# Prologue products that wait only for what they read, tile 0's last values moved, and the second norm of the last stage cut into four parts

**Trace summary.** The page is one execution under the profiler, slowest core; times in us unless marked ns, Lnnn a source line. Parts: engine busy times, 40 slices in busy tenths (PEclk is TensorE's granted clock), DMA queues, the critical chain, the costliest instruction groups (busy, mean ns, idle before and its releaser), DMA issues.

```text
span 1811.3 us, 19144 instructions
## 1 busy us (share of the span) xinstructions
PE 1591.9 (88%) x6124; PEld 912.1 (50%) x6124; DVE 1199.4 (66%) x3235; ACT 288.2 (16%) x907; POOL 575.2 (32%) x516
## 2 busy tenths in 40 slices
PE   8999989988898899899978889799997787889776
PEld 3595545755454444467634444357654343434332
DVE  0214687756677766866686786678567777777765
ACT  0100121111112110211111111121111211111111
POOL 0000344323244322322224332232323443444441
PEclk9999989989899999999989899899998998999998
DMA  9888999999999999999999999999999999999995
GB/s 397 340 305 282 408 393 422 420 420 421 421 403 421 421 421 421 422 421 420 421 409 409 407 413 422 421 400 421 421 421 410 408 416 390 421 420 412 422 415 227
DMA packets 101412, 728.35 MB, mean 402 GB/s; under 512 B 11264, under 2 KB 11712, under 8 KB 13120
## 3 DMA queue, kind: packets, MB, share of 16 engines
q0 software_dynamic: 73728, 536.90, 72.0%
q1 hardware_dynamic: 25920, 185.87, 25.4%
q10 hardware_dynamic: 1664, 4.37, 0.6%
HBM read 726.05 MB, written 1.05 MB: 401 GB/s over the span
## 4 chain that ended last, share of the span: by engine, by line
DMA 47%; PE 32%; DVE 13%; issue 4%; ACT 2%; DVEq 1%; POOL 1%; POOLq 0%; ACTq 0%
DMA uv_sb<-in_peer_uv,ints 47%; PE banks L600 13%; PE banks L408 10%; DVE uv_sb L1075 6%; PE banks L419 4%; PE banks L566 2%; DVE banks L1108 2%; DVEq L824 1%; ACT diag_sb L765 1%; PE banks L532 1%; ACT small L755 1%; POOL uv_sb L379 1%; DVE x_sb L992 1%; DVE small L1096 1%; DVE small L1091 1%
## 5 line engine op out<-in xcount | busy, mean ns | idle before, releaser
L600 PE MATMUL banks<-uv_sb,diag_sb 128*128 128x512 f32 x1792 | 864.6, 638 | 173.9 <-ACT diag_sb L765 173.7
L379 POOL DMA_INDIRECT uv_sb<-in_peer_uv,ints x512 | 575.0, 1123 | 1207.7 <-PE banks L600 616.7
L1075 DVE CUSTOM_DVE_ANT_0 uv_sb<-uv_sb,x_sb 128x1024 f32<-128x1024 f32 x512 | 612.7, 1223 | 304.9 <-DMA uv_sb<-in_peer_uv,ints 294.0
L600 PEld LDWEIGHTS banks<-uv_sb,diag_sb 128*128 128x128 f32 x1792 | 356.5, 204 | 634.1 <-issue 419.5
L755 ACT ACTIVATE small<-small 128x4 f32<-128x4 f32 (+2 forms) x131 | 27.0, 206 | 1117.5 <-DVE small L1091 1117.5
L408 PE MATMUL banks<-w_ring,xT_sb 128*128 128x512 f32 x416 | 182.9, 593 | 0.0
L765 ACT ACTIVATE diag_sb<-const_sb,small 128x128 f32<-128x128 f32 x448 | 145.2, 391 | 30.2 <-DVE small L1096 29.5
L408 PEld LDWEIGHTS banks<-w_ring,xT_sb 128*128 128x128 f32 x416 | 77.8, 190 | 91.8 <-issue 91.8
L566 PEld LDWEIGHTS banks<-x1T_sb,w_ring 128*128 128x128 f32 x992 | 115.3, 192 | 13.9 <-issue 12.9
L566 PE MATMUL banks<-x1T_sb,w_ring 128*128 128x128 f32 x992 | 115.9, 275 | 0.7 <-ACT x1T_sb L634 0.7
L419 PEld LDWEIGHTS banks<-xT_sb,w_ring 128*128 128x128 f32 x832 | 94.6, 192 | 2.1 <-issue 1.9
(11 more groups left out here) (131 smaller groups left out, 1045.3 us busy)
## 6 DMA issues: line engine op xcount, KB each, us to landing
w_ring<-in_w SPq DMA_DIRECT2D x143, 1024.0 KB, 10.3
uv_sb<-in_w SPq DMA_DIRECT2D x33, 1024.0 KB, 7.0
uv_sb<-in_peer_uv,ints POOLq DMA_INDIRECT x512, 17.0
const_sb<-in_consts ACTq DMA_DIRECT2D x1, 1096.0 KB, 9.9
x_sb<-in_x ACTq DMA_DIRECT2D x2, 512.0 KB, 16.6
pg_sb<-in_norms ACTq DMA_DIRECT2D x2, 512.0 KB, 5.5
xT_sb<-in_x_T ACTq DMA_DIRECT2D x3, 256.0 KB, 5.9
out<-x_sb SPq DMA_DIRECT2D x1, 512.0 KB, 12.9
```

The lines of the kernel that those rows point to most:

```text
L379: pool.indirect_dma_start(uv_rows[:, n % UV_RING, :], None, uv_flat, bass.IndirectOffsetOnAxis(ap=idx[h % 3][:, j:j + 1], axis=0)).then_in ...
L600: last = pe.matmul(acc[:, hf, :], diags[:, ROW_NO[n] % DIAGS, :], uv_rows[:, n % UV_RING, D + hf * BLK:D + (hf + 1) * BLK], start=False, s ...
L1075: dve.tensor_tensor_reduce(out=row, in0=row, in1=xs[:, head // PH % NT, :], scale=1.0, scalar=0.0, op0=ALU.mult, op1=ALU.add, accum_out=hd ...
```

**Old kernel.**

| what | before |
|---|---|
| time, median of 3 (lowest to highest) | 1811.03 us (1810.77 to 1813.62) |
| profiled execution: own time, span of the trace | 1813.08 us, 1811.3 us |
| mean granted TensorE clock | 0.946 of full speed |
| TensorE matmul busy | 1591.9 us, 88% |
| VectorE busy | 1199.4 us, 66% |
| DMA rate, first four fortieths of the span | 397, 340, 305, 282 GB/s |
| DMA rate, fortieths in the middle | 420 to 421 GB/s as a rule |
| chain that ended last, by engine | DMA 47%, PE 32%, DVE 13% |

**Reference program.**

```python
def token_mixer(x, w_in, w_moba_out, w_ret_out, w_out):
    proj = jnp.einsum('bsd,de->bse', x, w_in)
    q_a, k_a, v_a, q_r, k_r, v_r, g_r, gate_a, gate_r = jnp.split(proj, SPLIT_POINTS, axis=-1)
    ...
    y_a = moba_attention(rope_half(q_a), rope_half(k_a), v_a)
    y_r = silu(g_r) * group_norm(retention(rotate_retnet(q_r), rotate_retnet(k_r), v_r))
    merged = sigmoid(gate_a) * (y_a @ w_moba_out) + sigmoid(gate_r) * (y_r @ w_ret_out)
    return merged @ w_out

def peer_ffn(x, w_query, sub_keys, expert_u, expert_v):
    q = (x @ w_query).reshape(L, PEER_HEADS, 2, PEER_KEY_DIM // 2)
    s = jnp.einsum('lhpd,pkd->lhpk', q, sub_keys)
    s_top, i_top = lax.top_k(s, PEER_TOPK)              # 16 of 128, twice
    fin_s, fin_pos = lax.top_k(all_pair_sums(s_top), PEER_TOPK)
    g = jax.nn.softmax(fin_s, axis=-1)
    h = jax.nn.gelu(jnp.einsum('ld,lhkd->lhk', x, expert_u[fin_i]))
    return jnp.einsum('lhk,lhkd->ld', g * h, expert_v[fin_i])

for l in range(DEPTH):
    x = layer_norm(DN_ALPHA * x + token_mixer(x, ...), ln1_g[l], ln1_b[l])
    x = layer_norm(DN_ALPHA * x + peer_ffn(x, ...), ln2_g[l], ln2_b[l])
```

**Patch.** Five parts. TensorE waits for the identity matrix at step 6, ahead of its first transposition, and no longer ahead of its first product. For tile 0 alone the second half of the retention values (`v_r1`) is computed in step 9, between the transpositions of `q_r` and of `k_r`, and its two weight pieces come at that place in the order. The first half of `mix0` waits for `br_r0` and the second half for `br_r1`, in every tile. A query's first product waits for the first half of the transposed tile and its fifth for the second half. In the last stage the second norm of the tile before is taken in four parts, one in each of the slots 0 to 3; in the stages ahead of it, and for the last tile, it stays in one piece.

```diff
@@ -57,12 +57,19 @@
               20: (("mix0", 0), ("mix0", 1)), 21: (("mix1", 0), ("mix1", 1))}
 
 
+def mix_pieces(i, step):
+
+    if i == 0 and step in (4, 9):
+        return MIX_PIECES[4] if step == 9 else ()
+    return MIX_PIECES.get(step, ())
+
+
 def mix_fills(i, step):
 
     t = i % NT
-    return {1: ("xT0", "xT1") if i >= NT else (), 2: ("v_a",), 3: ("v_r0",), 4: ("v_r1",), 5: ("q_a",),
+    return {1: ("xT0", "xT1") if i >= NT else (), 2: ("v_a",), 3: ("v_r0",), 4: ("v_r1",) if i else (), 5: ("q_a",),
             6: ("k_a", "q_aT"), 7: ("q_r", "k_aT"), 8: ("k_r", "q_rT"),
-            9: ("k_rT", "s0", "s1") + (("s2", "s3") if t else ()), 10: ("sc0",) + (("sc1",) if t else ()) + ("g_r0",),
+            9: (() if i else ("v_r1",)) + ("k_rT", "s0", "s1") + (("s2", "s3") if t else ()), 10: ("sc0",) + (("sc1",) if t else ()) + ("g_r0",),
             11: ("pT0", "pT1") + (("pT2", "pT3") if t else ()), 12: ("ya", "g_r1"),
             13: ("yaT", "yr0", "yr1", "gate_a0"), 14: ("gate_a1",), 15: ("gate_r0",), 16: ("gate_r1", "yrT0", "yrT1"),
             17: ("br_a0", "br_a1"), 18: ("br_r0",), 19: ("br_r1",) + (("n1g0", "n1g1") if i else ()),
@@ -104,7 +111,7 @@
         fills.append(("q", head))
 
     def mix(tile, step):
-        pieces.extend((tile,) + p for p in MIX_PIECES.get(step, ()))
+        pieces.extend((tile,) + p for p in mix_pieces(tile, step))
         fills.extend((tile, f) for f in mix_fills(tile, step))
 
     for step in range(1, 22):
@@ -399,10 +406,12 @@
                     last = pe.transpose(bank[:, c * P:(c + 1) * P], part, ident)
                 last.then_inc(full(fill), 1)
 
-            def by_rows(tile, unit, lhs):
+            def by_rows(tile, unit, lhs, needs=()):
 
                 bank = start((tile, unit))
                 for half in range(2):
+                    for fill in needs[half:half + 1]:
+                        wait_used(pe, (tile, fill))
                     part = piece(tile, unit, half).rearrange("p (k n) -> p k n", n=BLK)
                     for k in range(4):
                         last = pe.matmul(bank, lhs[:, 4 * half + k, :], part[:, k, :],
@@ -449,7 +458,8 @@
                 yield
                 by_rows(i, "v_r0", xT)
                 yield
-                by_rows(i, "v_r1", xT)
+                if i:
+                    by_rows(i, "v_r1", xT)
                 yield
                 by_rows(i, "q_a", xT)
                 yield
@@ -465,6 +475,8 @@
                 wait_used(pe, (i, "q_r"))
                 transposes([rot[:, 0, c * P:(c + 1) * P] for c in range(4)], (i, "q_rT"))
                 yield
+                if i == 0:
+                    by_rows(i, "v_r1", xT)
                 wait_used(pe, (i, "k_r"))
                 transposes([rot[:, 1, c * P:(c + 1) * P] for c in range(4)], (i, "k_rT"))
                 wait_used(pe, (i, "k_aT"))
@@ -545,8 +557,7 @@
                 yield
                 if i:
                     norm_row(i, "n1b", i // NT)
-                wait_used(pe, (i, "br_r1"))
-                by_rows(i, "mix0", mergedT)
+                by_rows(i, "mix0", mergedT, ("br_r0", "br_r1"))
                 yield
                 by_rows(i, "mix1", mergedT)
                 yield
@@ -558,11 +569,13 @@
                 norm_row(i, "n2b", (i - 1) // NT)
 
             def query(head):
-                wait_used(pe, (head // PH, "x1T1"))
+                wait_used(pe, (head // PH, "x1T0"))
                 bank = start(("q", head))
                 part = piece(head // PH, "query", head % PH).rearrange("p (k n) -> p k n", k=KD)
                 for q in range(2):
                     for k in range(KD):
+                        if (q, k) == (0, 4):
+                            wait_used(pe, (head // PH, "x1T1"))
                         last = pe.matmul(bank[:, q * P:(q + 1) * P], part[:, k, q * P:(q + 1) * P], x1T[:, k, :],
                                          start=(k == 0), stop=(k == KD - 1))
                 last.then_inc(full(("q", head)), 1)
@@ -602,9 +615,10 @@
                                          start=False, stop=(head % PH == PH - 1 and j == NSEL - 1))
                     last.then_inc(uv_used, 1)
 
-            pe.wait_ge(ident_in, 16)
             first, mix = mixer(0), mixer(1)
             for step in range(1, 22):
+                if step == 6:
+                    pe.wait_ge(ident_in, 16)
                 next(first)
             next(mix)
             next(mix)
@@ -664,7 +678,8 @@
                 yield
                 copy(vr[:, t, 0:BLK], wait_full(act, (i, "v_r0")), (i, "v_r0"))
                 yield
-                copy(vr[:, t, BLK:D], wait_full(act, (i, "v_r1")), (i, "v_r1"))
+                if i:
+                    copy(vr[:, t, BLK:D], wait_full(act, (i, "v_r1")), (i, "v_r1"))
                 yield
                 yield
                 copy(qaT, four(wait_full(act, (i, "q_aT"))), (i, "q_aT"))
@@ -984,13 +1001,15 @@
                     wait_used(dve, (i, "n1b1"))
                 else:
                     dve.wait_ge(lnp_in, 16 * 2)
-                normalise(xs[:, t, :], xs[:, t, :], ln1_done)
+                for _ in normalise(xs[:, t, :], xs[:, t, :], ln1_done):
+                    pass
                 yield
                 yield
 
             def normalise(o, src, done, cuts=1):
                 dve.scalar_tensor_tensor(o, src, mv[:, 0, 0:1], lnp[:, 0, :], ALU.subtract, ALU.mult)
                 settle()
+                yield
                 for c in range(cuts):
                     at = slice(c * D // cuts, (c + 1) * D // cuts)
                     dve.scalar_tensor_tensor(o[:, at], o[:, at], ny[:, 0:1], lnp[:, 1, at], ALU.mult,
@@ -1109,14 +1128,21 @@
                                              ALU.add).then_inc(uv_used_dve, 1)
 
             def second_norm(tile, src):
+
                 for hf in range(2):
                     dve.bn_stats(stats[:, hf, :], src[:, hf * BLK:(hf + 1) * BLK])
                 settle()
                 dve.bn_aggr(mv[:, 0, :], stats[:, 0:2, :])
+                yield
                 rsqrt(1, EPS, 1.0)
+                yield
                 wait_used(dve, (min(tile + 1, TILES - 1), "n2g1"))
                 wait_used(dve, (min(tile + 1, TILES - 1), "n2b1"))
-                normalise(xs[:, tile % NT, :], src, ln2_done, 2 if tile == TILES - 1 else 1)
+                yield from normalise(xs[:, tile % NT, :], src, ln2_done, 2 if tile == TILES - 1 else 1)
+
+            def all_of(parts_of):
+                for _ in parts_of:
+                    pass
 
             first, mix = mixer(0), mixer(1)
             for step in range(1, 22):
@@ -1144,7 +1170,11 @@
                         next(mix)
                     if slot == 0 and stage:
                         dve.wait_ge(acc_out, stage)
-                        second_norm(stage - 1, xs[:, (stage - 1) % NT, :])
+                        norm2 = second_norm(stage - 1, xs[:, (stage - 1) % NT, :])
+                        if stage + 1 < TILES:
+                            all_of(norm2)
+                    if stage + 1 == TILES and slot < 4:
+                        next(norm2, None)
                     for h, quarter in SELECT_AT.get(slot, ()):
                         if here(stage, h):
                             select(stage * PH + h, quarter)
@@ -1153,7 +1183,7 @@
                     if step_at(stage, slot):
                         next(mix, None)
             row_free(dve, TILES * PH * NSEL - 1)
-            second_norm(TILES - 1, acc.rearrange("p a n -> p (a n)"))
+            all_of(second_norm(TILES - 1, acc.rearrange("p a n -> p (a n)")))
 
 
 def shape_constants():
```

**After the run.** The edit hardly moved the run time (-0.32%).

The changed kernel takes 1806.12 us (median of 8 runs, 1804.87 to 1807.57), beside 1811.82 us for the kernel before (8 runs, 1810.77 to 1813.87). The ratio is 0.9968, with a 95% interval of 0.9959 to 0.9978: it is 5.7 us faster, 4.0 to 7.4 us by the interval. The profiled execution took 1805.86 us, with a span of 1804.1 us in the trace.

What follows compares the result with a forecast made beforehand. Bound: TensorE, nearly without a gap, in the prologue; gathers at about 421 GB/s from about 200 us on. Waits 4.0, clock 2.5 and norm 2.0 sum to 8.5 us, so 1802.5 us, range 1798.5 to 1807.5.

Steps and rivals of the forecast that it cites:

- A wait removed in the prologue reaches the end: Prologue: TensorE works nearly without a gap, so time a wait gives back should reach the end, every later gather starting sooner.
- The waits, taken at 4.0 us: Prologue: four TensorE waits shortened or removed, together 4.0 us.
- The start: Kernel start: 7.4 us wait ending with the identity; the first weight piece cannot land much earlier, so 0.3 us gained.
- The wait for the rotated `k_r`: Prologue: TensorE's 1.8 us wait for k_r's rotation, filled with tile 0's last values and gone.
- The wait for the second merged half: Prologue: TensorE's 1.5 us wait for the second merged half goes.
- The query: Prologue: of the query's 0.7 us wait, 0.4 us gained.
- The low clock behind the wait: Behind the 1.8 us wait: clock 0.56, then 0.85, costing 3.4 us; filling the wait gives back 2.5 us.
- the prediction's alternative: Norm parts delay rows, moved values only shift the clock's dip: 1816 us with prologue gain lost; chance of slower 0.03.
- The cut norm, taken at 2.0 us: Last stage's start: DMA below 421 GB/s loses 4.0 us; VectorE's norm cut in four should give back 2 us.

**Why the prediction was right on the time and wrong on one of its parts.**

**What made the kernel faster is the prologue, all of it.** Eight traced kernels differ in where their first gather starts, from 171.0 to 178.0 us; from there to the end of the span every one needs 1632.0 to 1634.3 us, whatever else was changed:

| kernel | first gather, us | span, us | rest, us |
|---|---|---|---|
| before | 178.00 | 1811.3 | 1633.3 |
| before, last stage's norm cut in four | 176.77 | 1811.1 | 1634.3 |
| before, that norm left out | 177.36 | 1809.4 | 1632.0 |
| before, dummy products in the wait for `k_r` | 175.56 | 1808.9 | 1633.3 |
| before, waits split only | 174.47 | 1807.6 | 1633.1 |
| before, values moved only | 173.00 | 1806.5 | 1633.5 |
| changed kernel | 171.14 | 1804.1 | 1633.0 |
| changed kernel, norm in one piece | 171.00 | 1803.4 | 1632.4 |

The first three rows have the same prologue and scatter by 1.2 us, their mean being 177.4. Against it the changed kernel's 171.14 is a gain of 6.2 us, and the medians of the runs differ by 5.7 us (4.0 to 7.4). With only the values moved the kernel was 3.3 us faster (1808.41 us, ratio 0.9980, 0.9971 to 0.9989), with only the waits split 2.6 us (1809.81 us, ratio 0.9985, 0.9976 to 0.9995), and with everything but the cut norm it took 1805.42 us (ratio 0.9966, 0.9952 to 0.9979), no longer than with it (0.9968). The forecast was 1802.5 us in a range of 1798.5 to 1807.5; measured was 1806.12. Direction and range held, and the likeliest gain of 8.5 us was 2.8 too large. The time came out 1.4 us inside the upper bound; the range was wide enough to bear a term of 2.0 us that gave nothing. Step by step:

**A wait removed in the prologue reaches the end: right.** The table shows it. TensorE has no slack there and the weights come ahead of it, while the stages behind are filled by gathers at about 420 GB/s, which simply start sooner. The Trainium skill, in the page DMA: Bandwidth & Descriptors, section Where 436 GB/s comes from, puts the ceiling of a core's 16 DMA ports at 435 GB/s; the 420 to 422 GB/s of the full stretches here lie just under it. The same section lets about 358 GB/s of the HBM side bind transfers between HBM and SBUF, which the gathers are; with one core at work the measured rate is above that, and the measurement decides.

**The waits, taken at 4.0 us: near, 4.5.** The start gave 0.2 us, where 0.3 was taken: the first product starts at 7.29 to 7.46 us in the three traces that don't await the identity there, and at 7.45 to 7.71 in the five that do, since the first weight piece lands hardly before it. The wait for the rotated `k_r` gave 2.0 us: 1.8 of standing still, and 0.2 by which the transpositions behind it were longer (0.66 against 0.44 us, at the full clock too). The wait for the second merged half was taken at 1.5 us and gave 1.8. From the end of the gated branches to the end of the mixer's last product the kernel before takes 15.55 us and the changed one 13.75, as the 32 products behind the wait had taken 14.02 us against 13.75. The query gave 0.5 where 0.4 was taken.

**The low clock behind the wait: the mechanism right, its size read from a dear case.** The prediction worked out 3.4 us from a granted clock of 0.56 and 0.85, and took 2.5 of it. Filling TensorE's idle wait with two useless products kept the clock at 1.00 although VectorE's result came as late as ever, so it is the idleness that brings the lower level (1.2 GHz instead of 2.4). That kernel took 1810.85 us against 1811.66 (ratio 0.9994, 0.9984 to 1.0003). The values moved into the wait kept the clock at 1.00 from 55 to 75 us as well; the dip was not merely shifted, as the prediction's alternative had it. How much the low clock costs varies: four traced kernels have this stretch unchanged, and their mean granted clock between 55 and 75 us was 0.83, 0.91, 0.91 and 0.91. From the end of the product of `k_r` to the end of that of `g_r0` they took 15.8 us in the first and 14.1 to 14.2 in the other three, against 12.5 with the dummy products: the low clock cost 3.3 us once and 1.6 us three times. The 2.5 us taken were thus 0.9 too many for the usual case. The Trainium skill, page TensorE: Matmul & The Clock Gate, section HAM oscillation — how this bites in real kernels, describes a TensorE that waits for a DMA between groups of products, about 3 to 5 us each time, and begins the next group at the low clock. The traces agree that the low clock follows the wait, but here a wait of 1.8 us was enough in all four, and the clock fell 1.2 to 2.1 us after the work had begun again; where they differ, the measurement decides.

**The cut norm, taken at 2.0 us: wrong, it gave nothing that could be measured.** This is the step that failed. The dip was real and the cut did fill it: at the start of the last stage the DMA rate over 60 us was 393 GB/s before and 415 with the cut alone. But the prediction turned every GB/s below 421 into lost time, 4.0 us, and half of it into time at the end. It isn't: with the cut alone the kernel took 1812.83 us against 1811.66 (ratio 1.0005, 0.9996 to 1.0014), and with that norm left out altogether 1810.59 us (0.9995, 0.9986 to 1.0004). The last stage's gathers, from its first to its last, took 327.9 to 330.0 us in all eight kernels, 329.2 before, 329.3 with the cut, 328.5 without the norm. From its first gather to the end of the span it took 356.6 to 358.8 us: 358.8 before, 357.7 with the cut, 357.3 without the norm. Kernels with the dip move 420 to 422 GB/s in the 60 us behind it, those without it 410 to 415: what the smoother start wins is lost further on, in the kernel with the cut alone 1.2 of 1.3 MB over the next 180 us. The DMA engines do not stand still where that happens. Their busy share is 1.01 in a stretch of 413 GB/s as in one of 422, and it was so in the first 20 us of the dip too, 401 GB/s with a share of 1.01; only the next 20 us, 357 GB/s with 0.89, had idle DMA engines to fill. So a rate below 421 is no measure of lost time. Why the busy engines move less in some stretches, and so what sets the last stage's length, is not settled: 7 us of VectorE's time taken away at its start shortened it by 0.7 us, less than the 2.1 us by which traces with the norm in one piece differ, and no run changed the ring or the work further on.

Sum of what was found: 4.5 us of waits, about 1.6 of clock (3.3 in the trace read), 0 of the norm, so 6.1 us; measured were 5.7 (4.0 to 7.4), and 6.2 at the first gather. The 2.8 us too many were 2.0 for the norm and 0.9 for the clock, less 0.5 for the waits, and 0.4 that is left, within the interval.

**What to carry to other kernels.**

Ask of every stretch whether a microsecond saved in it starts something that fills the rest of the run: in the prologue it did, wait for wait, so splitting a wait by what each product reads and moving an independent product into it pays in full. A dip of the DMA rate is no loss until the whole stage's length moves; compare the stage from first to last transfer, not the dip, and read the engines' busy share beside the rate, which tells idle engines from busy ones that move less. And a clock dip of one trace is one draw: read it in a second execution before it goes into a sum.

**What the runs showed of the hardware.**

The low clock after one and the same idle wait of 1.8 us did not always cost the same: 1.6 us in three traces and 3.3 in a fourth. The start of the kernel has the same kind of scatter. The first 80 products take 36.07, 36.25, 36.66, 36.86 and 36.92 us in five traces, where 80 at the full clock, by the 6.87 us that 16 take later, would be 34.4: TensorE's first products are slow for a time that costs 1.7 to 2.6 us. In the trace of before the first of them come 0.86 us apart and the later ones 0.43, half and full speed, though the rows give a granted clock of 1.00 there; so the spacing of the products shows what the clock's column doesn't. The changed kernel fell on the long side (64 products in 29.99 us instead of 27.5). So two traces of kernels that differ by a few us in the prologue must be compared product by product. Done so, the 6.9 us between the first gathers of the kernel before and the changed one come out: 5.3 us at the wait for `k_r` and its low clock, 1.8 at the merged half, 0.5 at the query, less 0.8 of slower first products, 6.8 together.
